# Attention outputs of the tail computed transposed, with the probabilities normalized first

**Profiler page.** How to read it: one execution, slowest core, us unless ns; L and a number is a source line. 1 busy time by engine, 2 the same in 40 slices (tenths; PEclk the granted TensorE clock), 3 DMA queues, 4 the chain that set the end, 5 groups by cost and what they waited for, 6 DMA issues and landing times.

```text
span 1283.6 us, 24948 instructions
## 1 busy us (share of the span) xinstructions
PE 1251.2 (97%) x10578; PEld 1226.4 (96%) x10578; DVE 847.1 (66%) x1076; ACT 640.0 (50%) x857; POOL 79.6 (6%) x57
## 2 busy tenths in 40 slices
PE   7999999999999999999999999999999999999997
PEld 7999999989999999999999998999999999899996
DVE  6765666687766666876667687776666764446666
ACT  5333346766543334533335766543333554756543
POOL 1111011310000000000001121000000000000000
PEclk9999999999999999999999999999999999999999
DMA  8876565421466556466665532366555555325542
GB/s 287 242 222 197 178 230 164 153 100 39 160 212 189 191 196 195 161 211 197 196 202 170 154 130 67 99 204 193 195 196 196 187 182 178 118 82 158 172 150 113
DMA packets 171899, 220.34 MB, mean 172 GB/s; under 512 B 5360, under 2 KB 152560, under 8 KB 171696
## 3 DMA queue, kind: packets, MB, share of 16 engines
q1 hardware_dynamic: 168064, 213.66, 51.7%
q0 software_dynamic: 2080, 2.48, 1.1%
q10 hardware_dynamic: 1680, 3.13, 0.7%
HBM read 218.15 MB, written 3.42 MB: 173 GB/s over the span
## 4 chain that ended last, share of the span: by engine, by line
PE 86%; DVE 7%; ACT 5%; issue 1%; DMA 0%; SPq 0%; DVEq 0%; POOLq 0%; POOL 0%; ACTq 0%
PE pj L482 13%; PE pj L486 13%; PE pj L485 13%; PE acc L482 7%; PE acc L485 7%; PE acc L486 7%; PE tr L482 6%; PE tr L485 6%; PE tr L486 6%; PE acc L680 2%; PE acc L660 2%; ACT w_hi L955 1%; DVE w_lo L1272 1%; PE tr L650 1%; PE tr L672 1%
## 5 line engine op out<-in xcount | busy, mean ns | idle before, releaser
L1272 DVE TENSOR_TENSOR w_lo<-raw,w_hi 128x2048 fp32r<-128x2048 f32 (+1 forms) x205 | 456.4, 2227 | 231.0 <-ACT w_hi L955 229.6
L955 ACT ACTIVATE w_hi<-raw 128x2048 fp32r<-128x2048 f32 (+1 forms) x205 | 379.1, 1853 | 389.0 <-PE pj L482 141.5
L482 PE MATMUL pj<-hT_hi,w_hi 128*128 128x256 f32 x1056 | 295.7, 280 | 0.7 <-DVE scratch L1663 0.6
L486 PE MATMUL pj<-hT_hi,w_lo 128*128 128x256 f32 x1056 | 293.5, 278 | 0.0
L485 PE MATMUL pj<-hT_lo,w_hi 128*128 128x256 f32 x1056 | 293.5, 278 | 0.0
L482 PEld LDWEIGHTS pj<-hT_hi,w_hi 128*128 128x128 f32 x1056 | 198.5, 188 | 3.8 <-issue 2.4
L486 PEld LDWEIGHTS pj<-hT_hi,w_lo 128*128 128x128 f32 x1056 | 199.1, 189 | 0.0
L485 PEld LDWEIGHTS pj<-hT_lo,w_hi 128*128 128x128 f32 x1056 | 198.8, 188 | 0.3 <-issue 0.2
L482 PE MATMUL acc<-act_hi,w_hi 128*128 128x256 f32 x704 | 195.4, 278 | 2.9 <-issue 1.5
L485 PE MATMUL acc<-act_lo,w_hi 128*128 128x256 f32 x704 | 195.2, 277 | 0.0
L486 PE MATMUL acc<-act_hi,w_lo 128*128 128x256 f32 x704 | 195.2, 277 | 0.0
(11 more groups left out here) (219 smaller groups left out, 1874.0 us busy)
## 6 DMA issues: line engine op xcount, KB each, us to landing
raw<-in_w_in SPq DMA_DIRECT2D x47, 1024.0 KB, 5.3
raw<-in_ffn_w_down SPq DMA_DIRECT2D x44, 1024.0 KB, 5.0
raw<-in_ffn_w_gate SPq DMA_DIRECT2D x43, 1024.0 KB, 5.4
raw<-in_ffn_w_up SPq DMA_DIRECT2D x43, 1024.0 KB, 5.4
raw<-in_w_out SPq DMA_DIRECT2D x12, 1024.0 KB, 5.0
raw<-in_w_proj_a SPq DMA_DIRECT2D x4, 512.0 KB, 3.4
raw<-in_w_proj_b SPq DMA_DIRECT2D x4, 512.0 KB, 3.5
raw<-in_w_proj_c SPq DMA_DIRECT2D x4, 512.0 KB, 3.5
```

The lines of the kernel that those rows point to most:

```text
L482: ins = pe.matmul(out, lhs[0], rhs[0], start=first, stop=False, **kw)
L486: return pe.matmul(out, lhs[1], rhs[0], start=False, stop=last, **kw)
L955: act.activation(w_hi[r % RING][:, 0:w], raw[r % RING][:, 0:w], ACT.Copy).then_inc(hi_set, 1)
L1272: dve.tensor_tensor(w_lo[r % RING][:, 0:w], raw[r % RING][:, 0:w], w_hi[r % RING][:, 0:w].bitcast(F32), ALU.subtract).then_inc(lo_set, 1)
```

**Old kernel.**

- time, median of 3 runs: 1279.22 us (1278.36 to 1284.94)
- profiled execution, its own time: 1285.91 us
- span of the profiled execution: 1283.6 us
- PE busy: 1251.2 us, 97%
- DVE busy: 847.1 us, 66%
- ACT busy: 640.0 us, 50%
- share of PE in the chain that ended last: 86%
- granted PE clock, mean: 0.997

**Task.**

```python
def _layer(x, ...):
    h = _rmsnorm(x, norm_g)
    (a_x, a_z, b_q, b_k, b_v, b_z, c_q, c_k, c_v, c_z, gate_logits) = jnp.split(h @ w_in, offsets, axis=-1)
    ya = _pool_mixer(a_x, pool_w, pool_scale) * jax.nn.silu(a_z)
    yb = _swa_attention(b_q, b_k, b_v, sinks) * jax.nn.silu(b_z)     # 8 heads, 2 of keys and values, a sink in the sum
    yc = _moba_attention(c_q, c_k, c_v) * jax.nn.silu(c_z)           # 8 heads; at 256 tokens causal attention
    ga, gb, gc = jnp.split(jax.nn.sigmoid(gate_logits), N_BRANCH, axis=-1)
    merged = ga * (ya @ w_proj_a) + gb * (yb @ w_proj_b) + gc * (yc @ w_proj_c)
    return x + merged @ w_out
```

**Patch.** For the tail's units DVE now multiplies the exponentials with the reciprocals in `soft`, in place, and `probs` on PE waits for that. The products with the values are computed transposed: the values are the stationary operand, the transposed probabilities the moving one, and two heads write partitions 0 to 63 and 64 to 127 of one PSUM tile. DVE copies the result to `yT`, a view of `hn`. `yturn` has no transposes left: DVE multiplies `yT` with the gate, and ACT's `split` waits for that.

```diff
+        yT = hn[:].rearrange("p t (c s) -> p (t c) s", s=S)
...
+            def weigh_turned(u, f0, t, v):
+
+                wait_tr_done(pe, f0, 2)
+                ps = score_ps(u)
+                for c in range(2):
+                    for kt in range(t + 1):
+                        for b in range(2):
+                            h = HEAD[2 * c + b]
+                            ins = pe.matmul(ps[64 * b:64 * b + 64, c, 0:P], v(h, kt), probsT[u % 2][:, h, kt, :],
+                                            start=(kt == 0), stop=(kt == t))
                 ins.then_inc(pv_full, 1)
...
                 elif kind == "probs":
-                    pe.wait_ge(exp_set, 2 * L * U + k + 1)
+                    pe.wait_ge(prob_set, 4 * L + k + 1)
                     turn_probs(L * U + k, tr2[step], 4, UNITS2[k][1] + 1)
...
-                    weigh(L * U + k, tr2[("probs", k)], 4, t + 1, v)
-                elif kind == "yturn":
-                    pe.wait_ge(y_set, L * U + (4 if k == "b" else 8))
-                    turn_blocks(tr2[step], pair_blocks(hn, 0 if k == "b" else 512, 4), P)
+                    weigh_turned(L * U + k, tr2[("probs", k)], t, v)
...
                     step_(dve.reciprocal(rs, rs))
+                    e = probs[u % 2][:, :, 0:(t + 1) * P]
+                    step_(dve.tensor_tensor(e, e, rs.unsqueeze(2).to_broadcast((P, 4, (t + 1) * P)), ALU.mult), prob_set)
...
-                    c0 = (0 if m == "b" else 512) + 256 * hf
-                    heads_out(hn[:, t, c0:c0 + 256], u)
+                    c0 = (0 if m == "b" else 4) + 2 * hf
+                    step_(dve.tensor_copy(yT[:, c0:c0 + 2, t * P:(t + 1) * P], score_ps(u)[:, 0:2, 0:P]), y_set)
...
-                        f = tr2[step] + m
-                        wait_tr_full(dve, f)
...
-                        dve.tensor_tensor(z, z, tr[f % 2][:].rearrange("p (c a) b -> p c (a b)", c=2), ALU.mult
-                                          ).then_inc(tr_free[f % 2], 1)
+                        dve.tensor_tensor(z, z, yT[:, 4 * (b - 1) + 2 * m:4 * (b - 1) + 2 * m + 2, :], ALU.mult
+                                          ).then_inc(weighed, 1)
```

More of the change, by code:

```diff
@@ L153, in tr_fills @@
     if step[0] == "yturn":
-        return 1 if step[1] in "ABCD" else 2
+        return 1 if step[1] in "ABCD" else 0
     return {"latent": 2, "probs": 2, "pool": 2, "mixpool": 2, "xturn": 1}.get(step[0], 0)
@@ L315, in build @@
         merged = sem("merged")
+        weighed = sem("weighed")
         pj1, tr1 = [None] * L, [None] * L
@@ L682, in weigh @@
                 ins.then_inc(pv_full, 1)
+            def weigh_turned(u, f0, t, v):
[7 more added lines that the diff above has]
+                                            start=(kt == 0), stop=(kt == t))
+                ins.then_inc(pv_full, 1)
             def pair_blocks(view, c0, n):
@@ L1228, in _ @@
                 elif kind == "split":
-                    wait_tr_done(act, tr2[[("mixpool", 0), ("yturn", "b"), ("yturn", "c")][k]], 2)
-                    if k:
+                    if k == 0:
+                        wait_tr_done(act, tr2[("mixpool", 0)], 2)
+                    else:
+                        act.wait_ge(weighed, 2 * k)
                         wait_pj_full(act, pj2[("branch", 4 * k - 1)])
@@ L1238, in _ @@
                     act.activation(hT_hi[:, 2 * k:2 * k + 2, :], mT[:, 2 * k:2 * k + 2, :], ACT.Copy).then_inc(bh_set, 1)
-            for f in (tr2[("yturn", "c")], tr2[("yturn", "c")] + 1):
-                wait_tr_full(act, f)
+            act.wait_ge(weighed, 4)
             act.dma_start(final_row, a["final_norm_g_2"].unsqueeze(0).to_broadcast((P, D))).then_inc(final_in, 16)
```

**Estimate beforehand.** TensorE was taken to bound the tail, so its waits add to the end: 1279.2 - 2 (transposes) - 4 (column halves) + 21 (waiting for VectorE's normalization) = 1294 us, between 1284 and 1302.

**After the run.** The kernel now needs 2.1% more time.

The changed kernel took 1311.63 us (median of 4 runs, 1305.65 to 1312.55). The ratio of the two is 1.0211, 95% interval 1.018 to 1.0242, which is 27 us. The profiled execution took 1311.84 us, its span is 1309.5 us against 1283.6.

A forecast was written before the change was run, and what follows sets the result against it.

The forecast's parts named there:

- the sum: Whole kernel: 1279.2 us before, less 2 for transposes, less 4 for column halves, plus 21 of waiting, giving 1294 us.
- 21 us of waiting: Tail: TensorE's transposes of the probabilities wait for VectorE's normalization; 25 us unit by unit, taken as 21 us after overlap.
- 6 us of saving: Tail, TensorE: sixteen output transposes go, about 2 us; column halves side by side save up to 5.6 us, taken as 4.
- The direction: Whole kernel: slower by over 0.5% at chance 0.82, within 0.5% at 0.13, faster by over 0.5% at 0.05.
- the picture behind them: Tail: VectorE stands behind TensorE, with weight splits and evacuations ahead of the softmax step; fifth unit's probabilities 4.9 us late.
- The cut of the waits from 25 to 21 us: Tail: some waiting overlaps, since VectorE's backlog shrinks while TensorE stands still; 25 us of waits taken as 21 us.
- The strongest way to the other side: Tail: first stalls drain VectorE's backlog, some 5 us of waiting remain, halves overlap fully; about 1277 us, no separate chance given.

**Why the forecast of 1294 us was too low.**

**The main cause.** The kernel became 27 us slower because PE stands still in six places of the tail, 23.7 us in all, until DVE has normalized the probabilities of an attention unit (there are eight, of four heads and 128 queries each), and because its clock is halved for some microseconds behind five of them, which costs 8.0 us more. Step by step through four kernels, by the length of the tail in the trace, from its row product (the last matmul of `acc<-diag,ones`) to the end:

| kernel | tail, us | step, us |
|---|---|---|
| before | 247.5 | |
| transposed products alone, nothing normalized | 242.7 | -4.8 |
| multiplication added on DVE, its result not used, PE not waiting for it | 244.1 | +1.4 |
| PE waits for it, its waits filled with idle products | 265.8 | +21.7 |
| the change as it is, PE idle in the waits | 273.8 | +8.0 |

The normalization alone, without the transposed products, made the kernel 2.7% slower (ratio 1.0271), the whole change 2.1% (1.0211).

**The step that failed: the sum had no term for the clock.** The forecast took a standstill of PE for its length and no more. The granted clock was 1.00 through this part before; with the change it was 0.52 in the five microseconds behind the first wait, and products that came 0.115 us apart came 0.21 us apart there. With the waits filled by idle products the clock stayed at 1.00 and the tail was 8.0 us shorter; the difference grew behind the five long waits, by 1.2 to 2.5 us each, and nowhere else. The forecast added up to 15 us (21 us of waiting less 6 us of saving), the tail became 26.3 us longer. Of the 11.3 us between, 8.0 are the clock, 2.6 a saving put too high and 0.7 the waits. That 1311.63 us lies some 6 us further from 1294 has another reason: the forecast started from 1279.2 us, and executions differ ahead of the tail, whose row product lies between 1028.7 and 1036.1 us in the six traces of this case. Two of the four runs of the kernel before took 1284.94 and 1285.97 us, and its profiled execution of 1285.91 us and that of the changed kernel, 1311.84 us, are 26 us apart.

The trace of the kernel before held a sign of the missing term. Ahead of the tail's row product PE stood still for 1.81 us and then had eight products of one column, and the clock of the slices of 5 us around that place was below full:

```profile
1021.84 0.58 PE L511 MATMUL acc<-ones,hn 128*128 128x1 f32 x4 [1.81 <-DVE hn L1296]
```

```profile
1020.00:1025.00 5.00, 3.19 (x23) 0.87 0.02 5
1025.00:1030.00 5.00, 5.00 (x37) 0.79 0.69 208
```

**The direction and the waits were right, the picture behind them only in part.** The forecast was that PE would stand still because DVE's order puts weight splits (subtractions that make the low half of the weights) and evacuations (results taken out of PSUM) ahead of each softmax step. It expected waits of 4.6 us for the first unit, 8 us for the next three together, 4.9 us for the fifth, 7.3 us for the last and nothing for the sixth and seventh. Measured were 4.47, then 3.63 + 0.95 + 3.60 = 8.2, 3.86, 7.21, and nothing. But it took DVE to be behind with a backlog. At the first, the second and the last wait DVE had been idle for over 4 us (4.66, 4.12 and 4.03) ahead of the split: it waited for ACT's copy of the weight slot, which stands in ACT's order behind the exponentials of the same unit.

**The cut of the waits from 25 to 21 us came out in size, by luck in its reason.** The forecast cut them because DVE's backlog was to shrink while PE stands still. The waits hardly shrank (23.7 us). With the waits filled, PE spent 24.5 us in them (20.7 us of idle products and 3.8 us of standstill), yet the tail grew by only 21.7 us. In return, waits that PE has in the kernel without the new wait got shorter or went: those for two of DVE's evacuations from 2.6 and 2.0 to 1.4 and 1.4 us, one of 0.9 us for a buffer that ACT frees and one of 0.4 us for a split of DVE to nothing. These are 3.1 us, and 24.5 - 3.1 is near 21.7. This is read from the traces; it was not tried by itself.

**The saving was put too high.** The forecast took 2 us for the sixteen transposes of the outputs and 4 us for heads that run side by side in two column halves, 6 us. The halves do run side by side: the weighing, the products of probabilities and values, kept PE busy for 6.6 us where it was 11.4 us, 4.8 us less. But the tail with the transposed products and no wait was only 4.8 us shorter in all, and 3.4 us with DVE's multiplication beside it. PE's waits for DVE grew, by 1.3 us in the one and by 2.7 us in the other; the rest of the difference is open.

**The strongest way to the other side did not come.** It had the first waits drain DVE's backlog, so that some 5 us of waiting stay. The last wait was the longest, 7.21 us. DVE's delay comes anew with each of these units, since the weight copy on ACT stands behind the unit's own exponentials and the split, the evacuation and the softmax step behind that copy; at the first, second and last wait there was no backlog that a pause could have drained.

**What to carry to other kernels.**

Before an operation is put between two engines, compare in the old trace when the consumer got there and when the producer's queue would come to it; the difference is the wait, however short the operation is. Look also at what the producer does ahead of that: if it is idle there and waits for a third engine, a pause of the consumer will not let it catch up. Where the consumer is TensorE and the wait is several microseconds, look for the granted clock behind standstills in the old trace and add a term for it. Work that is saved on the bounding engine is worth its records only until that engine meets the next buffer that another one has to free.

**What the runs showed of the hardware.**

Standstills of 3.60 to 7.21 us cost more than themselves: TensorE's granted clock was at its lower level for part of the time behind them, while behind one of 0.95 us it stayed full. Five such standstills cost 8.0 us on top of their own length, 1.2 to 2.5 us each. Length alone does not decide it: behind a standstill of 1.81 us that eight products of one column followed, the same in all six kernels, the clock fell in five of the traces (0.87 and 0.79 in two slices of the kernel before) and stayed at 1.00 in the sixth, that of the multiplication kept but not waited for. Idle products of about 0.45 us each (46 of them, 20.7 us) kept the clock at 1.00 through the five long pauses. And plain float32 products with 64 stationary columns do overlap in the two column halves: with 128 moving columns they came 0.055 us apart, where transposes of 128 moving columns came 0.11 us apart, and 96 records of 0.27 us took 6.6 us, in place of 11.4 us for as many with 128 stationary and 64 moving columns.
